# Down projection of a ConvFFN: the rounding of the third weight panel moves in ScalarE's order from behind the last operand block to behind the fifth of eleven

## The edit

In each layer's ConvFFN ScalarE's `split_hi(pb + 2)` is called behind `operand_hi(15)`, the fifth of the blocks 11 to 21, where it was called behind `operand_hi(21)`. Nothing else differs.

```diff
                 gelu(None, j)
                 for k in range(FC // 2, FC):
                     operand_hi(k)
-                split_hi(pb + 2)
+                    if k == 15:
+                        split_hi(pb + 2)
                 log_exp_table()
```

## The computation

```python
def conv_ffn(h, buf, w_gate, w_up, conv_w, conv_b, w_down):
    T = h.shape[1]
    u = h @ w_gate
    upad = jnp.concatenate([buf.astype(u.dtype), u], axis=1)
    c = conv_b + sum(conv_w[j] * upad[:, j:j + T] for j in range(CONV_W))
    y = (jax.nn.gelu(c) * (h @ w_up)) @ w_down
    return y, upad[:, -(CONV_W - 1):]
```

## Where the time went without the edit

| | |
|---|---|
| time, median of three | 1489.68 us |
| profiled execution, its own time | 1488.01 us |
| its span | 1486.3 us |
| TensorE matmul busy | 1433.2 us (96%) |
| VectorE busy | 913.7 us (61%) |
| ScalarE busy | 676.8 us (46%) |
| GpSimd busy | 567.6 us (38%) |
| granted TensorE clock, mean | 0.992 |

### One profiled run, no edit

One profiled execution on the slowest core, in us unless ns is written; L12 is line 12 of the kernel. 1 busy time (PEld: TensorE's weight loads), 2 busy tenths in 40 slices (PEclk: granted clock), 3 DMA queues, 4 the chain that ended last, 5 costly groups with the idle time before them and its releaser, 6 DMA issues.

```text
span 1486.3 us, 31086 instructions
## 1 busy us (share of the span) xinstructions
PE 1433.2 (96%) x11156; PEld 1309.2 (88%) x11156; DVE 913.7 (61%) x1503; ACT 676.8 (46%) x1281; POOL 567.6 (38%) x555
## 2 busy tenths in 40 slices
PE   6999999998999999999999999998998999999997
PEld 6999999998999999998886566665988999999997
DVE  5642447589999991226466744443479999994223
ACT  5333345365666672216313444443264666664211
POOL 2433113244555554341230044441324555554433
PEclk9999999999999999999999999999999999999999
DMA  4242222222232322222321099981312323223221
GB/s 164 72 143 86 106 94 101 90 68 91 98 108 90 113 92 96 95 81 93 111 72 33 1 281 284 285 261 40 113 35 86 106 92 113 85 85 97 91 95 69
DMA packets 56714, 160.19 MB, mean 108 GB/s; under 512 B 7633, under 2 KB 27602, under 8 KB 55330
## 3 DMA queue, kind: packets, MB, share of 16 engines
q1 hardware_dynamic: 50466, 137.82, 27.6%
q0 software_dynamic: 6144, 20.98, 4.6%
HBM read 150.72 MB, written 8.05 MB: 107 GB/s over the span
## 4 chain that ended last, share of the span: by engine, by line
PE 42%; DVE 5%; issue 3%; ACT 2%; POOL 1%; POOLq 0%; ACTq 0%; DVEq 0%
PE lin L2226 14%; PE lin L2575 12%; PE lin L2776 4%; PE px L2817 2%; PE px L2854 2%; PE lin L2296 1%; PE px L2764 1%; PE px L2821 1%; PE px L2784 1%; PE lin L2730 1%; PE px L2352 1%; POOL w_l L710 1%; PE px L2840 0%; DVE pr L2061 0%; PE lin L2746 0%
## 5 line engine op out<-in xcount | busy, mean ns | idle before, releaser
L715 POOL TENSOR_TENSOR w_l<-w_raw,w_h 128x1024 fp32r<-128x1024 f32 (+1 forms) x62 | 177.0, 2855 | 359.5 <-ACT w_h L830 234.9
L2226 PE MATMUL lin<-xg_h,w_h 128*128 128x272 f32 x848 | 195.4, 303 | 19.0 <-DVE xg_l L1431 11.4
L2226 PE MATMUL lin<-xg_h,w_l 128*128 128x272 f32 x848 | 184.9, 290 | 0.0
L2226 PE MATMUL lin<-xg_l,w_h 128*128 128x272 f32 x848 | 184.7, 290 | 0.0
L2575 PE MATMUL lin<-xq_h,wq_r 128*128 128x272 f32 x864 | 172.9, 293 | 7.6 <-ACT part L1115 7.3
L2575 PE MATMUL lin<-xq_h,w_l 128*128 128x272 f32 x576 | 166.0, 288 | 0.0
L2575 PE MATMUL lin<-xq_h,w_h 128*128 128x272 f32 x576 | 166.0, 288 | 0.0
L2575 PE MATMUL lin<-xq_l,w_h 128*128 128x272 f32 x576 | 165.4, 287 | 0.0
L2226 PEld LDWEIGHTS lin<-xg_h,w_h 128*128 128x128 f32 x848 | 138.3, 191 | 27.1 <-issue 20.6
L830 ACT ACTIVATE w_h<-w_raw 128x1024 fp32r<-128x1024 f32 (+2 forms) x71 | 77.1, 1088 | 176.2 <-PE lin L2226 150.4
L2226 PE MATMUL lin<-a_h,w_h 128*128 128x272 f32 x704 | 154.3, 290 | 2.4 <-POOL w_l L715 2.4
(11 more groups left out here) (406 smaller groups left out, 3238.6 us busy)
## 6 DMA issues: line engine op xcount, KB each, us to landing
wq_raw<-w SPq DMA_DIRECT2D x38, 1024.0 KB, 4.9
w_raw<-w SPq DMA_DIRECT2D x61, 512.0 KB, 3.5
w_raw<-w SPq DMA_DIRECT2D x30, 704.0 KB, 4.0
pages<-cache SPq DMA_DIRECT2D x128, 160.0 KB, 3.7
pages<-cache POOLq DMA_DIRECT2D x128, 160.0 KB, 3.8
St<-state SPq DMA_DIRECT2D x4, 1024.0 KB, 5.5
gla_s<-St SPq DMA_DIRECT2D x4, 1024.0 KB, 3.9
w_raw<-w SPq DMA_DIRECT2D x4, 576.0 KB, 3.9
```

What stands on the lines that cost most here:

```text
L715: g.tensor_tensor(w_l[:, p % 2, 0:n], w_raw[:, p % 2, 0:n], w_h[:, p % 2, 0:n].bitcast(F32), ALU.subtract).then_inc(w_lo, 1)
L2226: last = mm(lin[:, 2 * out_set + half, 0:HALF], w[:, slot, (w0 + k) * P:(w0 + k + 1) * P], (v[ch] if isinstance(v, list) else v[:, ch, :]) ...
```

## Expected

TensorE was taken to bound the stretch; removing its two stops for the third panel, 2 × 1.21 = 2.4 us, took 1489.7 us to 1487.3 us, stated as 1487.2 us, range 1485.2 to 1489.0 us.

## On the chip

Change in run time: -0.41%.

The changed kernel takes 1482.61 us (median of six, 1482.38 to 1483.66) where the kernel before takes 1489.72 us (1487.67 to 1490.15): ratio 0.9959, 95% interval 0.9948 to 0.9970. That is 6.1 us less by the ratio, and well outside the range that was forecast.

What follows compares the result with a forecast made beforehand.

Steps and rivals of the forecast that it cites:

- The stop was for the rounded panel, and an earlier rounding removes it: Down projection, each layer: TensorE's stop for the third panel goes, the panel being there 2 us ahead of need.
- The rounding isn't held up by the first panel's release: ScalarE, layer 0's down projection: it reaches the rounding at 554.39 us, the first panel is released at 553.21 us.
- The delay of the last six blocks stays hidden: Their rounding comes 1.37 us later, VectorE's last remainder ends near 560.3 us; TensorE takes them up from 565.4 us.
- Each stop is worth its idle time, 2 × 1.21 us: TensorE's two stops for the third panel, one per layer: 2.4 us less, 0.16%.
- What is saved is carried to the end unchanged, because TensorE paces what follows: Behind the down projection: the 2.4 us saved reach the kernel's end, 1489.7 us becoming 1487.3 us.

Runs made afterwards that it cites:

- the first comparison: The changed kernel beside the kernel before: 1482.61 us against 1489.72 us, ratio 0.9959.
- the second: The changed kernel, no edit, once more beside the kernel before, on another chip: 1483.55 us against 1488.53 us, ratio 0.9971 (0.9961 to 0.9981).
- the first profile of the changed kernel: Profiled execution of the changed kernel, 1482.41 us by its own time, against 1488.01 us for the kernel before.
- the second profile: Profile of the changed kernel run again, no edit, on another chip; measured 1483.55 us, ratio 0.9971 to the kernel before.

## Afterwards

### Why the prediction was wrong

The main cause: the change takes away two stops of TensorE for the third weight panel, 1.49 us each, and because layer 0's stop is gone TensorE comes 1.49 us earlier to stops near 730 and 1147 us, behind which its clock then stays up or comes back sooner, another 1.8 us. The forecast had 2.4 us for the stops and nothing behind them. With 1.5 us of extra matmuls put in behind layer 0's removed stop, and everything else as in the changed kernel, the lower clock returned at both places: the trace shows 1.1 and 1.0 us lost there beside the 1.5 us. The time was 1487.26 us, 1.1 us under the kernel before on the same chip (1488.32 us), where the changed kernel without them, on another chip, was 5.0 us under it (1483.55 us beside 1488.53 us). The extra work accounts for 1.5 us of these 3.9 us. By the ratios (0.9990 and 0.9971, each known to about 0.001) it is 2.8 us, and the rest, 1.3 us, would not be clear of noise by itself: that the rest is the clock rests on the traces.

- *The stop was for the rounded panel, and an earlier rounding removes it.* Right. In layer 0 ScalarE rounds the panel behind five blocks with no wait, 553.41 to 554.78 us; GpSimd's low part is there at 558.10 us, and TensorE goes on at 560.54 us without a pause, as it does in layer 1. With the rounding put back behind the last block in the changed text, both stops returned and the time was that of before, ratio 1.0005.
- *The rounding isn't held up by the first panel's release.* Right: even when it is called one block earlier still, behind the fourth, ScalarE rounds it at once, and the time is the same, 1483.32 us beside 1483.55 us.
- *The delay of the last six blocks stays hidden.* Right, but with less margin than was said. VectorE's low part of the last block was to be there near 560.3 us, which is 559.4 us in the profile after, as that lies 0.9 us earlier by then; it was there at 561.85 us, because one of VectorE's six operations took 3.32 us beside GpSimd's, 2.6 us more than the others. TensorE takes the first of these blocks from about 564.3 us on.
- *Each stop is worth its idle time, 2 × 1.21 us.* This term was mis-sized: 1.49 us each from matmul start to matmul start, 2.98 us in all. Idle time in the trace runs from the end of the matmuls before; the overlap of neighbours that the stop breaks (0.16 us) and a slower first pair (0.11 us) are paid as well.
- *What is saved is carried to the end unchanged, because TensorE paces what follows.* This is the step that failed. It took TensorE's speed behind the down projection as fixed, and the clock had no term in the sum. Stops of the same length (1.13 and 0.84 us before, 1.12 and 0.84 us after) were followed by the lower clock when they came at 729 to 732 us and not when they came 2.4 us earlier (1.49 us by the change, the rest by this execution's start); the stretch from the last pair ahead of them to the fifth behind shrank from 7.14 to 6.13 us. Behind the long stop near 1147 us the lower level lasted half as long, 0.8 us less. With the new order in layer 0 alone the trace has both gains (the median fell by 2.3 us, which alone would not tell); with it in layer 1 alone it has neither (1.0 us).

The Trainium skill, "TensorE: Matmul & The Clock Gate", section "What's actually happening", says that a gate passes all or half of the array's clock by how busy the array was, on a watch that runs freely and isn't restarted when the kernel starts. The trace agrees so far that only two levels occur (shares of 1.00 and 0.50, and means between them where a window has both) and that equal stops have unequal outcomes (a share of 0.79 behind them before, 1.00 after). If the watch stood at random against the kernel's start, a shift would gain nothing on average beyond the stops, a ratio of 0.9980 (2.98 us of 1489 us) by estimate; the first comparison's interval, 0.9948 to 0.9970, lies below that. So it seems not to have stood at random in these executions; why, no run shows. In the four profiles in which layer 0's old stop or the extra matmuls keep TensorE late, the last pair ahead of the stops near 730 us starts at 728.8 to 729.9 us and the lower clock follows; in the four others it starts at 726.4 to 727.6 us and none follows. Yet single executions differ: one of the kernel before took 1484.31 us at a mean clock of 0.997, and one with the extra matmuls 1482.52 us, also at 0.997.

Not settled is about 1 us: the first comparison gives 6.1 us by its ratio (4.5 to 7.7), the second 4.3 us (2.8 to 5.8), and stops and clock together give 4.8 us, which lies within both. In the first profile of the changed kernel 0.87 us were won in the first 20 us, ahead of every changed instruction, and in the second profile they were not: that part was luck.

### What to carry to other kernels

Price a removed stop from matmul start to matmul start, not by its idle time. In this kernel, which TensorE paces, a shift of 1.49 us also moved every later stop against TensorE's clock, and the traces show 1.8 us more from that; look at the granted clock behind each later stop in both traces before explaining a surplus, and give back the shift with dummy work to see whether it returns. Where the clock takes part, one profile of each kernel isn't enough to tell an effect from one execution's luck.

### What was not expected of the hardware

At the lower clock level a pair of these matmuls starts every 0.45 us, at the upper one every 0.25 us, as behind the stops near 730 us before the change:

```profile
734.82 0.66 PE L2226 MATMUL lin<-cq_l,w_h 128*128 128x272 f32 x2
735.27 0.61 PE L2226 MATMUL lin<-cq_h,w_l 128*128 128x272 f32 x2
735.72 0.41 PE L2226 MATMUL lin<-cq_h,w_h 128*128 128x272 f32 x2
735.97 0.41 PE L2226 MATMUL lin<-cq_l,w_h 128*128 128x272 f32 x2
```

The stretch near 732 us cost 1.01 us and the part of the one near 1149 us that went away 0.76 us.

VectorE, subtracting two tensors in SBUF, stood still beside a GpSimd operation that had started first. VectorE's subtractions for the last six blocks (the low parts) after the change, shortest, median and longest in ns:

```profile
L1858 DVE TENSOR_TENSOR a_l<-a,a_h x6: 711/712/3324, 555.4 to 561.1; 128x544 fp32r<-128x544 f32 x6
```

The first took 3.32 us in place of 0.71 us, while GpSimd's subtraction, which had begun at 554.86 us, took 3.24 us, no longer than those without VectorE beside them (3.22 us at 562.25 us); before the change GpSimd's began at 559.08 us, just behind the start of VectorE's last one (559.0 us), and took 3.72 us. The Trainium skill, "SBUF — State Buffer", section "Who interferes with whom", says that a VectorE instruction with two inputs in SBUF contends with GpSimd's reads, and that the one issued later is blocked wholly; the trace agrees.

A gain can also be eaten up at once. In the changed kernel's first profile the clock was up at 240 to 244 us, where its share was 0.60 before and 0.57 in the changed kernel's second profile, and TensorE then waited for a weight panel instead:

```profile
244.36 0.52 PE L2227 MATMUL lin<-xg_h,w_h 128*128 128x272 f32 x2 [1.20 <-POOL w_l L715]
```

There the net gain was under 0.1 us.
